# Weight sums of a Strassen-form SwiGLU kept in DRAM after the first of three row chunks, and a shorter dependence chain for its activation sums

**Profiler page.** The page is one execution under the profiler, slowest core; times in us unless marked ns, Lnnn a source line. Parts: engine busy times, 40 slices in busy tenths (PEclk is TensorE's granted clock), DMA queues, the critical chain, the costliest instruction groups (busy, mean ns, idle before and its releaser), DMA issues.

```text
span 3821.7 us, 51471 instructions
## 1 busy us (share of the span) xinstructions
PE 3481.2 (91%) x20460; PEld 2576.5 (67%) x20460; DVE 1662.6 (44%) x3950; ACT 639.9 (17%) x1525; POOL 560.3 (15%) x624
## 2 busy tenths in 40 slices
PE   7999899999999999997877968988889998999998
PEld 4666565666567777665655734444678997899998
DVE  3445603223312223315534458743455465365554
ACT  1000011000011101012223426630111111111111
POOL 3111100000000000000001100000122432234443
PEclk8999999999999999997787869999989999999999
DMA  6565554232334332334345331031032332234443
GB/s 158 178 189 171 169 143 118 83 101 71 92 113 117 102 98 71 102 123 109 48 88 157 130 99 54 8 125 33 11 113 80 112 105 89 67 96 114 136 131 107
DMA packets 608057, 402.22 MB, mean 105 GB/s; under 512 B 91420, under 2 KB 584844, under 8 KB 603340
## 3 DMA queue, kind: packets, MB, share of 16 engines
q1 hardware_dynamic: 579740, 314.10, 29.5%
q0 software_dynamic: 13824, 67.12, 5.6%
q10 hardware_dynamic: 14256, 17.71, 1.3%
HBM read 367.95 MB, written 36.13 MB: 106 GB/s over the span
## 4 chain that ended last, share of the span: by engine, by line
PE 80%; DVE 11%; issue 2%; DMA 2%; SPq 2%; ACT 2%; POOL 1%; DVEq 0%; another core or an unknown queue 0%; ACTq 0%; POOLq 0%
PE psum L4367 20%; PE psum L409 17%; PE psum L419 9%; PE psum L440 7%; PE psum L449 3%; PE psum L3743 3%; PE psum L1385 2%; DVE arena L3600 1%; PE psum L3509 1%; PE psum L3519 1%; PE psum L3901 1%; PE psum L3498 1%; PE psum L2681 1%; PE psum L4016 1%; DMA arena<-in_ffb_up 1%
## 5 line engine op out<-in xcount | busy, mean ns | idle before, releaser
L4367 PE MATMUL psum<-arena 128*128 128x192 f32 (+1 forms) x5544 | 888.2, 322 | 48.0 <-POOL arena L4360 17.8
L4367 PEld LDWEIGHTS psum<-arena 128*128 128x128 f32 x5544 | 868.4, 193 | 69.0 <-issue 20.6
L409 PE MATMUL psum<-arena 128*128 128x384 f32 (+1 forms) x2112 | 680.2, 477 | 20.5 <-DVE arena L557 11.8
L409 PEld LDWEIGHTS psum<-arena 128*128 128x128 f32 x2112 | 396.7, 192 | 248.0 <-issue 21.8
L419 PE MATMUL psum<-arena 128*128 128x384 f32 (+1 forms) x1056 | 332.8, 472 | 0.0
L440 PE MATMUL psum<-arena 128*128 128x384 f32 (+3 forms) x816 | 272.8, 491 | 5.9 <-DVE arena L557 5.9
L419 PEld LDWEIGHTS psum<-arena 128*128 128x128 f32 x1056 | 197.3, 190 | 113.0 <-issue 0.7
L4356 POOL TENSOR_TENSOR arena<-arena 128x512 f32<-128x512 f32 (+2 forms) x114 | 133.1, 1168 | 945.9 <-DMA arena<-in_ffb_up 371.0
L440 PEld LDWEIGHTS psum<-arena 128*128 128x128 f32 (+1 forms) x816 | 153.9, 193 | 103.0 <-issue 26.0
L4490 DVE SCALAR_TENSOR_TENSOR arena<-psum,arena 128x192 f32<-128x192 f32 (+1 forms) x336 | 114.2, 344 | 205.4 <-PE psum L4367 204.1
L449 PE MATMUL psum<-arena 128*128 128x264 f32 (+3 forms) x576 | 136.0, 397 | 0.0
(11 more groups left out here) (588 smaller groups left out, 4082.2 us busy)
## 6 DMA issues: line engine op xcount, KB each, us to landing
arena<-in_ffa_up SPq DMA_DIRECT2D x132, 512.0 KB, 5.3
arena<-in_ffb_up SPq DMA_DIRECT2D x132, 512.0 KB, 3.9
arena<-in_ffa_down SPq DMA_DIRECT2D x48, 704.0 KB, 4.7
arena<-in_w_in SPq DMA_DIRECT2D x27, 1024.0 KB, 5.8
arena<-in_ffb_down SPq DMA_DIRECT2D x72, 384.0 KB, 3.5
arena<-in_w_in SPq DMA_DIRECT2D x9, 1056.0 KB, 5.7
pT<-arena ACTq DMA_DIRECT2D x32, 192.0 KB, 5.0
arena<-in_ffb_down SPq DMA_DIRECT2D x24, 256.0 KB, 2.9
```

The costliest lines, as they stand in the source:

```text
L409: ins = mm(b[:, 0:n], w[:, g, k], hC[:, k, 0:n], start=(k == 0), stop=(k == KD - 1))
L4367: ins = pe.eng.matmul(out, left[:, k], right[:, k], start=(first and k == 0), stop=(k == n - 1), skip_group_check=True)
```

**Starting point.**

- time, median of 3 runs: 3830.82 us (3830.54 to 3836.68)
- profiled execution: own time, span: 3823.47 us, 3821.7 us
- PE, share of the span: 3481.2 us, 91%
- DVE / ACT / POOL, share of the span: 44% / 17% / 15%
- the matmul line of this SwiGLU (L4367), busy, idle before: 888.2 us, 48.0 us
- its first and last matmul: 2752.8 and 3804.0 us
- DMA, mean over the span: 105 GB/s
- load of an up half (512 KB), issue to landing: 3.9 us
- load of a down half (384 KB), issue to landing: 3.5 us

**Reference program.**

```python
D_MODEL, D_FF = 1024, 2816            # 1024 prompt rows and 64 sample rows

def _swiglu(h, w_up, w_down):
    gate, up = jnp.split(h @ w_up, 2, axis=-1)
    return (jax.nn.silu(gate) * up) @ w_down

# last sub-layer:  x += 0.5 * _swiglu(rms_norm(x), ffb_up, ffb_down)
```

**Modification.** The sums S1, S2, S4 and S3 of the 38 weight blocks are made in the first chunk only. There each is also stored to a new DRAM tensor `ws`, from a place that may be overwritten only once the store has landed. In the second and third chunks GpSimd and VectorE make no weight sums; SyncE loads the four sums from `ws`, and of the lift half only A22, as A21 isn't read there. TensorE then waits for the gate half ahead of the first product and for the sums ahead of the second. In all three chunks the activation sums are made in the order T1, T2, T3, T4, with T3 = T2 - B11 in place of B22 - B12, each is waited for by the product that reads it, T1 is made a step earlier, and the last product of the step before always stands behind the second product of a step, in the first down of a pass too.

```diff
--- before.py
+++ after.py
@@ -229,12 +229,14 @@
         x_kept, sample_heads_stored = sem("x_kept"), sem("sample_heads_stored")
         gate_in, lift_in, weights_summed, h_summed = nq_in, slab_in, pages_summed, pages_used
         products_made, evacuated, snaps_made, tanhs_made, act_summed = up_full, up_read, proj_full, proj_read, gates_made
+        sums_stored, third_stored = wo_in, rw_stored
         late_norm_sums = (5, 1, sums_full, sums_read)
         stage_ends = sem("stage_ends")
         pT = nc.dram_tensor("pT", [2056, R], F32, kind="Internal").ap()
         pR = nc.dram_tensor("pR", [R, PR_W], F32, kind="Internal").ap()
         pooled = nc.dram_tensor("pooled", [64, 4, NB * PAST // 64], F32, kind="Internal").ap()
         xs = nc.dram_tensor("xs", [P, KD, R], F32, kind="Internal").ap()
+        ws = nc.dram_tensor("ws", [38, P, 4 * 512], F32, kind="Internal").ap()
         mixT = nc.dram_tensor("mixT", [D, R], F32, kind="Internal").ap()
 
         def engine(eng):
@@ -4231,15 +4233,14 @@
                 FFB += [("up", c, q, f) for f in range(2 * a, 2 * z)]
                 FFB += [("down", c, q, p) for p in range(KD // 2)]
 
+        KEPT = len(FFB) // 3
+
         def chunk_end(c):
             return len(FFB) // 3 * (c + 1) - 1
 
         def up_before(m):
 
             return next((g for g in range(m - 1, -1, -1) if FFB[g][0] == "up"), None)
-
-        def starts_downs(m):
-            return FFB[m][0] == "down" and FFB[m][3] == 0
 
         def up_number(m):
             return sum(g[0] == "up" for g in FFB[:m])
@@ -4248,13 +4249,12 @@
         VS_0, PROJS_0, GATES_0, GATE_0 = 3 * V_A, 3 * A_A, 3 * FT, 32 * 5
         PRODUCTS, EVACUATED = {}, {}
         for m in range(len(FFB)):
-            order = ["P1", "last", "P5"] if starts_downs(m) else ["P1", "P5", "last"]
-            for name in order + ["P6", "P2", "P3", "P7"]:
+            for name in ["P1", "P5", "last", "P6", "P2", "P3", "P7"]:
                 if name != "last" or m:
                     PRODUCTS[m - (name == "last"), name] = VS_0 + len(PRODUCTS) + 1
-            if FFB[m][0] == "up":
-                order = ["last", "S3", "g1", "g2", "w1", "u2", "w2", "a2"]
-            for name in order + (["S3", "P6", "P2", "P3", "P7"] if FFB[m][0] == "down" else []):
+            third = ["S3"] if FFB[m][1] == 0 else []
+            for name in (["last", *third, "g1", "g2", "w1", "u2", "w2", "a2"] if FFB[m][0] == "up" else
+                         ["P1", "P5", "last", *third, "P6", "P2", "P3", "P7"]):
                 if name != "last" or m:
                     EVACUATED[m - (name == "last"), name] = VS_0 + len(EVACUATED) + 1
         PRODUCTS[len(FFB) - 1, "last"] = VS_0 + len(PRODUCTS) + 1
@@ -4311,6 +4311,7 @@
             kind, c, q, x = FFB[m]
             if m >= 2:
                 sp.wait_ge(products_made, PRODUCTS[m - 2, "P2"])
+            if 2 <= m < KEPT + 2:
                 sp.wait_ge(weights_summed, GATHERS + m - 1)
                 sp.wait_ge(evacuated, EVACUATED[m - 2, "S3"])
             if kind == "up":
@@ -4326,20 +4327,71 @@
             kind, c, q, x = FFB[m]
             if m >= 3:
                 sp.wait_ge(products_made, PRODUCTS[m - 3, "last"])
+            if 3 <= m < KEPT + 3:
+                wait_third_stored(sp, m - 3)
             if kind == "up":
                 src = I["ffb_up"][0].rearrange("(k p) c -> p k c", p=P)[:, :, FF + x * P:FF + (x + 1) * P]
             else:
                 a, z = PASSES[q]
                 src = I["ffb_down"][0].rearrange("(k p) c -> p k c", p=P)[:, 2 * a:2 * z, (2 * x + 1) * P:(2 * x + 2) * P]
             n = src.shape[1]
-            sp.eng.dma_start(lift_w[:, m % 3, 0:n * P].rearrange("p (k c) -> p k c", k=n), src,
-                             allow_slow_non_contiguous=True).then_inc(lift_in[m % 3], 16)
+            dst = lift_w[:, m % 3, 0:n * P].rearrange("p (k c) -> p k c", k=n)
+            if c and kind == "up":
+                src, dst = src[:, 4:8], dst[:, 4:8]
+            elif c:
+                src, dst = src[:, 1:n:2], dst[:, 1:n:2]
+            sp.eng.dma_start(dst, src, allow_slow_non_contiguous=True).then_inc(lift_in[m % 3], 16)
+
+        def wait_sums_stored(eng, m):
+            eng.wait_ge(sums_stored[m % 2], 16 + 16 * (m // 2 + 1))
+
+        def wait_third_stored(eng, m):
+            eng.wait_ge(third_stored[m % 2], 16 * (5 - m % 2) + 16 * (m // 2 + 1))
+
+        def kept_sums(m):
+
+            n = left_of(m)["S1"].shape[1]
+            x = ws[m % KEPT, :, 0:4 * n * P].rearrange("p (s k c) -> p s k c", s=4, k=n)
+            return x[:, 0:3], x[:, 3]
+
+        def sums_at(m):
+
+            n = left_of(m)["S1"].shape[1]
+            return sums_w[m % 2].rearrange("p (s x) -> p s x", s=3)[:, :, 0:n * P].rearrange("p s (k c) -> p s k c", k=n)
+
+        def store_sums(sp, m):
+
+            sp.wait_ge(weights_summed, GATHERS + m + 1)
+            sp.eng.dma_start(kept_sums(m)[0], sums_at(m), allow_slow_non_contiguous=True).then_inc(sums_stored[m % 2], 16)
+
+        def store_third(sp, m):
+
+            sp.wait_ge(evacuated, EVACUATED[m, "S3"])
+            sp.eng.dma_start(kept_sums(m)[1], left_of(m)["S3"], allow_slow_non_contiguous=True).then_inc(third_stored[m % 2], 16)
+
+        def load_sums(sp, m):
+
+            sp.wait_ge(third_stored[m % 2], 16 * (5 - m % 2) + 16 * (KEPT // 2))
+            sp.eng.dma_start(left_of(m)["S3"], kept_sums(m)[1], allow_slow_non_contiguous=True).then_inc(lift_in[m % 3], 16)
+            sp.wait_ge(products_made, PRODUCTS[m - 2, "P3"])
+            sp.wait_ge(sums_stored[m % 2], 16 + 16 * (KEPT // 2))
+            sp.eng.dma_start(sums_at(m), kept_sums(m)[0], allow_slow_non_contiguous=True).then_inc(lift_in[m % 3], 16)
+
+        def lifts_in(m):
+
+            return LIFTS_0[m % 3] + 16 * sum(1 if g < KEPT else 3 for g in range(m % 3, m + 1, 3))
 
         def ffb_sp(sp, c):
             for m in range(chunk_end(c - 1) + 1, chunk_end(c) + 1):
                 if m + 2 < len(FFB):
                     load_lift(sp, m + 2)
                     load_gate(sp, m + 2)
+                if c == 0:
+                    store_third(sp, m)
+                    if m + 1 < KEPT:
+                        store_sums(sp, m + 1)
+                if KEPT <= m + 2 < len(FFB):
+                    load_sums(sp, m + 2)
                 yield
                 if FFB[m][0] == "up":
                     yield
@@ -4347,12 +4399,13 @@
         def ffb_gp(gp):
 
             gp.wait_ge(out_v[2], 9 + NB + 2 * KD)
-            for m in range(len(FFB)):
+            for m in range(KEPT):
                 w = left_of(m)
                 gp.wait_ge(gate_in[m % 2], GATE_0 + 16 * (m // 2 + 1))
-                gp.wait_ge(lift_in[m % 3], LIFTS_0[m % 3] + 16 * (m // 3 + 1))
+                gp.wait_ge(lift_in[m % 3], lifts_in(m))
                 if m >= 2:
                     gp.wait_ge(products_made, PRODUCTS[m - 2, "P3"])
+                    wait_sums_stored(gp, m - 2)
                 gp.eng.tensor_tensor(w["S1"], w["A21"], w["A22"], ALU.add).then_inc(gpsimd_done, 1)
                 gp.wait_ge(gpsimd_done, gp.done(gpsimd_done))
                 gp.eng.tensor_tensor(w["S2"], w["S1"], w["A11"], ALU.subtract).then_inc(gpsimd_done, 1)
@@ -4387,21 +4440,27 @@
                     pe.wait_ge(h_made, pe.due(h_made, KD))
                     if m:
                         pe.wait_ge(evacuated, EVACUATED[m - 1, "P3"])
-                pe.wait_ge(weights_summed, GATHERS + m + 1)
+                if c == 0:
+                    pe.wait_ge(weights_summed, GATHERS + m + 1)
+                else:
+                    pe.wait_ge(gate_in[m % 2], GATE_0 + 16 * (m // 2 + 1))
                 product(pe, x, A["A11"], B["B11"])
-                if starts_downs(m):
-                    last_pe(pe, m - 1)
-                    pe.wait_ge(act_summed, GATES_0 + 4 * j + 3)
+                if c:
+                    pe.wait_ge(lift_in[m % 3], lifts_in(m))
                 if up:
-                    pe.wait_ge(h_summed, GATHERS + 4 * c + 3)
+                    pe.wait_ge(h_summed, GATHERS + 4 * c + 1)
+                else:
+                    pe.wait_ge(act_summed, GATES_0 + 4 * j + 1)
                 product(pe, z, A["S1"], B["T1"])
                 yield
-                if m and not starts_downs(m):
+                if m:
                     last_pe(pe, m - 1)
                 if up:
                     pe.wait_ge(snaps_made, PROJS_0 + 3 * u + 1)
+                    pe.wait_ge(h_summed, GATHERS + 4 * c + 2)
                 else:
                     pe.wait_ge(evacuated, EVACUATED[m, "P1"])
+                    pe.wait_ge(act_summed, GATES_0 + 4 * j + 2)
                 product(pe, x, A["S2"], B["T2"], first=False)
                 if m:
                     pe.wait_ge(evacuated, EVACUATED[m - 1, "last"])
@@ -4416,7 +4475,12 @@
                     pe.wait_ge(snaps_made, PROJS_0 + 3 * u + 3)
                 else:
```

(30 more changed lines are left out.)

**Predicted.** The prediction took TensorE as the bound in the second SwiGLU, with 888.2 us of matmuls and 48.0 us idle before them. Its terms, -14 - 9 + 7 = -16 us, gave 3815 us, likely range 3798 to 3840 us.

**Effect.** Change in run time: -1.2%.

The changed kernel takes 3784.14 us, median of 4 runs (3780.21 to 3789.50), against 3830.68 us for the kernel before in the runs beside it. The ratio is 0.9882 with a 95% interval of 0.9863 to 0.9902: 1.2% faster, about 45 us (46.5 us between the two medians).

A forecast was written before the change was run, and what follows sets the result against it.

The forecast's parts named there:

- The step that failed: Second SwiGLU: 76 of 114 VectorE third sums and two thirds of GpSimd's sums dropped, worth nothing by themselves.
- Term 1: 12 waits for the last activation sum before each pass's first down, 17.2 us: 3 us kept, 14 taken off.
- Term 2: 7 waits for GpSimd, 17.8 us: about 9 us end in later chunks; about 7 us given back for slow transfers.
- The traffic: Later chunks' up steps load 1.75 MB, not 1 MB: some 190 and 235 GB/s, below some 290 GB/s capacity.
- The rival by which stores and loads in one queue delay every load: Sums 0.3 us late in 114 steps: +34 us, about 3849 us; chance of slower by over 0.2%: 0.16.
- can only win idle time: Second SwiGLU: every matmul stays, so only the 48.0 us idle before its 888.2 us of matmuls can shrink.

**Why the prediction was wrong.**

**The main cause.** Most of the gain of about 45 us, some 27 us, came because GpSimd's weight sums, gone from the second and third of the three row chunks, had held up VectorE in the second. There VectorE's products and sums of 192 columns with two operands in SBUF took 525 to 926 ns in the mean, by line, in place of 358. The half of them that started while a GpSimd operation ran all ended 0.21 to 0.22 us after it. VectorE works in order, so the memory attention and the output rows woven into the second chunk came late, and TensorE waited. The number that shows it: with the change in place and GpSimd made to do three operations a step on constants, for nobody, the second chunk went from 368.0 to 394.9 us (391.9 with only the new order of activation sums, 397.6 before the change) and the kernel from 3784.14 to 3811.44 us. With memsets in their place the sums stayed at 358 ns, the second chunk took 374.1 us and the kernel 3791.24 us. What is left of the gain, a third of it, is the new order (5 to 6 us), the waits for the weight sums themselves (9.3 us in the second and third chunks, against 4.1 us of new waits for loads) and what differs from run to run. The Trainium skill (SBUF — State Buffer, Who interferes with whom) has this rule: VectorE and GpSimd share a pair of ports, a VectorE instruction with two SBUF inputs contends with a GpSimd instruction that reads SBUF, and the later one blocks until the other is done. This case's traces agree: 926 against 357 ns beside reads, 358 ns beside writes.

**The step that failed.** The prediction said that the weight sums dropped from VectorE and GpSimd "run beside TensorE and are worth nothing by themselves". For VectorE's third sum that was right: with S3 still made in all chunks the kernel took 3782.76 us, no slower than the changed one. For GpSimd's sums it was wrong: put at nothing, they cost about 27 us. They were costed as work of an engine with time to spare, and what they do to the engine beside it was left out, though the profile of before had a sign: the 128x192 product of an up took 500 ns on average over the three chunks, and the sum of like shape that reads PSUM took 347 ns. The direction, faster, came out as forecast, but mostly by a path that the forecast had at nothing.

**Term 1, 17.2 us of waits for the last activation sum, forecast to give 14 us.** Too large. The new order alone took 3820.90 us against 3826.41 us, a ratio of 0.9984 (0.9969 to 0.9998): 5 to 6 us, and at most 12. Those waits went away, but in the second chunk others for VectorE grew, from 1.5 to 4.2 us for its additions into x and from 0.9 to 3.7 us for the scaling of the norm. And with the old order kept, making the weight sums in the first chunk alone took these waits from 11.1 to 0.2 us in the other two and left them in the first (6.1 and 5.9 us): most of the wait was VectorE being held up in the very sums that TensorE waited for.

**Term 2, 17.8 us of waits for GpSimd, forecast to give 9 us and to give back 7 us.** About right. The waits were 17.8 us before; after, 10.1 us are left in the first chunk, and 4.1 us of waits for loads of sums are new: 3.6 us less in all, where the forecast had 2.

**The traffic.** About right. The forecast put it at some 190 and 235 GB/s from 3400 to 3500 us and from 3600 to 3700 us, in the second and the third chunk; 204 and 242 GB/s were measured there, at DMA shares of 0.66 and 0.78. The first chunk, with 1 MB loaded and up to 1 MB stored in each step, took 387.9 us with the change and 386.9 us with the order alone. The rival by which stores and loads in one queue delay every load, for 34 us, did not come about.

**What was missing from the sum: other waits, and TensorE's clock.** The forecast said that the change "can only win idle time", and took it from the 48.0 us before this SwiGLU's own matmuls. But 7.5 of the 19.3 us of idle time won in the second chunk lay before woven-in matmuls (waits of 16.0 us before, 8.5 after). And busy time fell too, by 10.4 us in the second chunk with the same number of matmuls. Two stretches of the kernel before show one way to it (the columns end with granted clock, DMA share and GB/s); each pair is a pause of TensorE and the stretch just behind it:

```profile
3231.70:3235.80 4.10, 0.00 (x0) 0.00 (x0) 3.79 (x9) 0.32 (x1) 3.02 (x3) 1.00 0.00 0
3236.10:3239.50 3.40, 3.40 (x14) 2.66 (x13) 0.00 (x0) 0.00 (x0) 0.00 (x0) 0.50 0.00 0
3253.10:3255.50 2.40, 0.01 (x1) 0.01 (x1) 0.28 (x2) 2.00 (x9) 0.00 (x0) 1.00 0.00 0
3256.60:3260.00 3.40, 3.40 (x12) 2.25 (x12) 0.00 (x0) 1.13 (x3) 0.00 (x0) 0.50 0.02 5
```

After a pause of 4.1 and of 2.4 us TensorE ran at 1.2 in place of 2.4 GHz for 3.4 us. Summed over the second chunk, from the granted clock in each trace:

| kernel | second chunk, us | TensorE idle | at half clock | length - idle - half of that |
|---|---|---|---|---|
| before | 397.6 | 29.6 | 27.3 | 354.4 |
| new order alone | 391.9 | 26.9 | 23.9 | 353.0 |
| kept sums, old order | 369.0 | 8.6 | 13.7 | 353.5 |
| changed, S3 by VectorE | 368.0 | 10.4 | 10.2 | 352.5 |
| changed | 368.0 | 10.3 | 10.2 | 352.5 |
| changed, GpSimd with three reading operations a step | 394.9 | 23.6 | 41.0 | 350.8 |
| changed, GpSimd with six memsets a step | 374.1 | 11.5 | 20.5 | 352.4 |

Idle time and half of the time at half clock account for all seven lengths to within 4 us. So the 29.6 us of the second chunk are 19.3 us of idle time, 8.5 us of clock and 1.8 us of rest. That half of the time at the lower clock is lost agrees with the Trainium skill (TensorE: Matmul & The Clock Gate, Terms), which puts the penalty at that time times one minus the clock ratio. In the third chunk GpSimd's work is not seen to lower the clock: it was busy for 122 us there in the run with three reading operations a step, at a granted clock of 1.00.

That fewer pauses are what spared the clock is argued from where the half-clock stretches stand; no run changed the clock alone. In the kernel before, the second chunk has 11 pauses of over 1 us and seven half-clock stretches, and six of these begin within 2 us of a pause's end. The changed kernel has 5 such pauses and two stretches. Not every pause is followed by one: in the changed kernel one of 2.00 us, up to 3153.70 us, was not, and the same pause in the run with memsets was. Nor does every stretch have a pause ahead: one of 6.8 us (from 3331.7 us before, from 3307.1 us after) began 5 us into a run of 64 matmuls of only 32 columns in the memory attention, with no pause of over 1 us in the 20 us before it. So the share of the clock differs between runs. In the first chunk, whose code is the same in the changed kernel and in the runs with reads and with memsets, TensorE was at half clock for 32.8, 39.6 and 32.8 us, and the chunk took 387.9, 392.7 and 387.5 us. Whether the 5.1 us of clock that the run with memsets has over the changed kernel come from GpSimd's work or from such differences stays open. The same holds for a part of the 15.4 us in the run with reads.

**The third chunk's 6.6 us** are idle time (11.5 to 5.0 us): 6.5 us of waits for GpSimd went, and 3.4 us of waits for loads of sums came; waits for VectorE fell from 4.5 to 0.9 us. These 6.6 us don't hang on VectorE being held up: with GpSimd busy again for nobody the chunk took 255.8 us, against 264.7 before the change.

**What to carry to other kernels.**

Work on GpSimd that reads SBUF is not free just because GpSimd has time: look for VectorE instructions of one shape whose mean differs with where their operands lie, or which end just behind a GpSimd instruction, and count the waits for VectorE in those stretches among what its removal can bring. Keeping the sums cost 52 MB more read from HBM and 35 MB more written over the kernel, at DMA shares of up to 0.78, and only 4.1 us of waits for loads. Where TensorE is the bound, a pause can cost its length and part of the clock behind it, so the idle time before its matmuls is not the upper limit of a gain.

**What the runs showed of the hardware.**

- A VectorE sum of 192 columns with two operands in SBUF that starts while a GpSimd operation reads SBUF waits for the rest of it: 0.68 to 1.44 us against 0.36 us, each of 33 ending 0.21 to 0.22 us after it (second chunk of the kernel before). Those that had started first, 8 of them, kept their 0.36 us. One with an operand in PSUM is not held up (358 ns in both kernels).
- Small VectorE copies from SBUF to SBUF, with one source, are held up by writes too: the 64x32 copy took 387 ns in the mean beside GpSimd's sums, 325 ns beside its memsets and 179 ns alone. Beside memsets, the four that were held up ended 0.03 to 0.04 us after a memset. The sums with two sources were not held up by memsets (358 ns).
- Loads and stores of 190 GB/s in the first chunk and loads of 227 GB/s in the third left TensorE's matmuls as they were: its busy time was 360.07 us before and 358.35 us after in the first chunk, and 253.24 and 253.09 us in the third.
